# Old retention state of a hybrid attention/retention step: from eight full matmuls a head to four with 32 stationary columns

## The chip, the cores and the metric

One Trainium2 chip, one program on all 8 NeuronCores, no traffic between the cores. The metric is the device time in microseconds of the slowest core. Before the change it is 772.79 us, the median of 3 runs (772.01 to 774.0).

## What is computed

One layer of a streaming encoder on 1024 prompt tokens and 64 sample tokens (next frames of a running stream), width 1024, all in fp32: forgetting attention (16 heads), retention (4 heads, key width 256, value width 512), gates, projections and an MLP. The change is in the retention of the sample tokens. The reference's line for one chunk is

```python
o = jnp.einsum('bhnm,bmhv->bnhv', s, vf) + jnp.einsum('bnhk,hn,bhkv->bnhv', qf, q_dec, state)
```

The first term comes from the tokens of the chunk itself. The second is the old state's part: the rotated query of a sample token, times a decay that grows with its position, times the state of the head (256 x 512) that the stream brought along. For a prompt token the state is zero, so it has no second term.

## The kernel before, in words

Each core owns 128 prompt tokens and 8 sample tokens (OWN_P, OWN_S), M = 136 columns, and computes everything for these; keys and values it needs of all tokens. It is written by hand for the five engines with semaphores: the order of the program text is the order of each engine's queue.

Weights come through a ring of 5 slots of 512 KB each (one "unit", 128 x 1024 fp32), loaded by SyncE's queue (line 436) in the fixed order of the list UNITS (lines 75 to 115). A load waits until its slot is spent, which TensorE or, for the weights that are split in two parts, VectorE says. A unit is 8 blocks of 128x128, and the helper `unit` (line 1346) makes 8 fp32 matmuls of it, block stationary, 136 or 256 columns moving, accumulated in one PSUM bank. The profile shows each fp32 matmul as two records, and a weight load with each.

The stages around the change, on TensorE:

- Keys, scores and gates (lines 1485 to 1496). Head by head, key products (L1370), scores of the own queries (L1471), sample scores (L1478) and the gates' units (L1353 with h_own). Scores, sample scores and gates share PSUM banks 6 and 7 in turns; `shared_bank(use)` waits until the use before the last has been read (semaphore bank_free), which VectorE says: for a gate, ScalarE applies the sigmoid (L665) and VectorE multiplies into sg (L1014). The last three gates and the sample scores of head 3 end this stage.
- The history products (L1507, L1517, "attend"), 8 steps. Rather than computing values and then weighing them, the kernel weighs the input rows with the scores (sh) and with the keys (kdh), one block of 128 input columns a step; the value weights come after. Rows are loaded by ScalarE's queue (steps 0 and 1) and by SyncE's (the others, line 458). VectorE scales results out of PSUM (lines 1057 to 1060), splits rows in two parts (L1037) and rebuilds h, the normalised input (lines 1053 to 1071); ScalarE works between these.
- The y stage (lines 1528 to 1560). Per head, 4 value units times sh give y, 4 x 128 value columns by 136 tokens, in banks 3 to 6. For head 0 the same units times kdh also give the new state. The old state is one more unit per head: its 8 blocks are stationary, and the moving side is qd, the decayed queries as 136 columns, of which POOL sets the 128 of the prompt tokens to zero (lines 527 to 529). For heads 1 to 3 this comes first (`start`), for head 0 last, since its queries are turned into qd only then. VectorE copies y out of PSUM (lines 1104 and 1120), ScalarE squares it, VectorE adds the squares, TensorE sums over partitions (L1527), and VectorE normalises and applies the gates.
- Then two query units, the value tiles of the attention (L1592), and the rest of the layer.

The decayed queries themselves are made early, by one product on VectorE (L993, qd_own).

Of the kernel before, what the change touches and what calls it, by code (L numbers as in the profile page):

```python
# [26 lines left out]
P = 128  # L27
# [14 lines left out]
WARM = 17  # L42
BANK = 512
HF, DF = 16, 64
PAIRS = HF // 2
# [36 lines left out]
U_KR += _units(RET, 2)  # L82
U_G += _units(RET, 6)
U_VS = [_units(RET, 1)]
U_V = _common("V", 1)
# [4 lines left out]
U_VS[0] += _units(RET, 1)  # L90
U_VS[0][0:0] = _units(RET, 1)
U_K = _common("K", 1)
U_VS += [_units(RET, 1 + NV) for _ in range(HR - 1)]
GA_FIRST = 4
# [82 lines left out]
B_RT = 2 * HR  # L177
B_SCORES = B_RT + 2
KD_BANK = 3

# [27 lines left out]
def memory(nc):  # L208
# [34 lines left out]
    assert at[0] >= x_end  # L243
    place("qd_own", [P, 2 * HR, OWN_S]); place("sg", [P, HR * NV, M])
    side = at[0]
# [11 lines left out]
    rs_at = at[0]  # L257
    place("rs", [P, TOK])
    c_end = at[0]
    at[0] = side  # L260
    place("hf", [P, 2, TILES + 1, P])
# [11 lines left out]
    place("state", [P, NV, 2 * P]); place("state_t", [P, NV, P]); place("y_step", [P, M])  # L273
    place("qd", [P, 2 * HR, M])
    assert at[0] <= s_end
# [46 lines left out]
def build(nc, ins, outs):  # L322
# [25 lines left out]
    v_s_zeroed = sem("v_s_zeroed")  # L348
    cs_loaded, q_prods, q_rotated, qd_ready = sem("cs_loaded"), sem("q_prods"), sem("q_rotated"), sem("qd_ready")
    k_prods, k_rotated = sem("k_prods"), sem("k_rotated")  # L350
    c_done, table_loaded, table_ready = sem("c_done"), sem("table_loaded"), sem("table_ready")
    s_rounded, s_split = sem("s_rounded"), sem("s_split")
    kd_rounded, kd_split, qd_own_ready = sem("kd_rounded"), sem("kd_split"), sem("qd_own_ready")
    sigmoids = sem("sigmoids")
    rows_loaded = sems("rows_loaded", 2)
    hf_rounded, hf_split = sem("hf_rounded"), sem("hf_split")
    sh_done, kdh_done, sh_taken, kdh_taken = sem("sh_done"), sem("kdh_done"), sem("sh_taken"), sem("kdh_taken")
    old_added = sem("old_added")
    state_t_loaded, state_taken, state_out = sem("state_t_loaded"), sem("state_taken"), sem("state_out")
# [60 lines left out]
    group_gain = lambda o: mem["gains"][:, 3 * DC + o:3 * DC + o + 1]  # L420
    half = lambda a: slice(a * DF, (a + 1) * DF)
    pair_blocks = lambda g, t: (HOME[2 * g, t], HOME[2 * g + 1, t])
    v_tile = lambda g, t, m: (lambda lo, hi: mem["v"][:, lo:hi + 1:hi - lo, :, m, :])(*pair_blocks(g, t))
    probs = lambda a: mem["probs1" if a else "probs0"]
    LAST_Y = U_VS[HR - 1][NV]
    K_DONE = lambda p, s: NS * (2 * HR + p) + s + 1
# [4 lines left out]
    @block.sync  # L431
    def _(sp):
        def load(u):
            if u >= RING:
                sp.wait_ge(spent[slot_of(u)], u // RING)
            sp.dma_start(ring(u), ins["w_ret" if UNITS[u] == RET else "w_common"][ROW[u]])\
                .then_inc(loaded[slot_of(u)], 16)

        def load_x(c):
            sp.dma_start(mem["x"][:, c, :], ins["x_t"][c]).then_inc(x_loaded[c], 16)  # L440

        def load_piece(q):
            u, n = U_KR[q // 2], q % 2
            sp.dma_start(ring(u)[:, n * D // 2:(n + 1) * D // 2], ins["w_ret"][u, :, n * D // 2:(n + 1) * D // 2])\
                .then_inc(loaded[slot_of(u)] if n else w_piece[q // 2], 16)

        load_piece(0)
        sp.dma_start(mem["gains"][:], ins["gains"]).then_inc(norm_consts, 16)
        for c in range(1, DC):
            load_x(c)  # L450
            if c % 2 and c < DC - 1:
                load_piece(c // 2 + 1)
        for u in range(U_KR[2], U_G[-1] + 1 + RING):
            load(u)
# [5 lines left out]
        for u in range(U_G[-1] + 1 + RING, len(UNITS)):  # L460
# [12 lines left out]

    @block.gpsimd
    def _(pool):
        pool.wait_ge(squared, DC)
        for name in ("cos", "sin"):
# [48 lines left out]
        pool.dma_start(mem["state_t"][:].rearrange("p v n -> p (v n)"), ins["state_t"]).then_inc(state_t_loaded, 16)  # L526
        pool.wait_ge(qd_own_ready, 1)
        nc.gpsimd.memset(mem["qd"][:, :, 0:OWN_P], 0.0).then_inc(qd_ready, 1)
        nc.gpsimd.tensor_copy(mem["qd"][:, :, OWN_P:M], mem["qd_own"][:]).then_inc(qd_ready, 1)

# [3 lines left out]
        for a in range(2):  # L534
            pool.wait_ge(fox_zeroed, 1 + a)
            nc.gpsimd.memset(mem["k_st"][half(1 - a), a, 1, :].bitcast(F32), 0.0).then_inc(fox_zeroed, 1)
        for m in range(2):
            nc.gpsimd.tensor_copy(mem["h_s"][:, :, m, :], mem["h"][:, m, :, SEQ:TOK].bitcast(F32)).then_inc(h_s_ready, 1)
# [344 lines left out]
    def _(dve):  # L883
# [108 lines left out]
        dve.wait_ge(q_rotated, 2)  # L992
        nc.vector.tensor_tensor(mem["qd_own"][:], mem["q_rot"][:, :, OWN_P:M], mem["q_dec"][:], ALU.mult).then_inc(qd_own_ready, 1)  # L993
        rest(3)
# [52 lines left out]
        gates(HR - 1)  # L1047
        weigh_sample(HR - 1)
        hf_rest(1)

# [4 lines left out]
        for f in range(DC):  # L1055
# [7 lines left out]
            if f + 2 < DC:  # L1063
                hf_rest(f + 2)
            if f >= 1:
                h_split_again(f - 1)
# [30 lines left out]
        for i in range(HR):  # L1097
            for v in range(NV):
                o = NV * i + v
                if i == 0:  # L1100
                    rest(SPLIT.index((U_V[0:2] + U_ZF + U_K[0:1])[v]))
                wait_done(dve, U_VS[i][1 + v])
                if i:
                    nc.vector.tensor_copy(mem["y"][:, o, :], bank(3 + v, M)).then_inc(y_taken, 1)
                else:
                    b = (7, 2)[v % 2]
# [6 lines left out]
                if v == 1 and i >= 1:  # L1113
                    normalise(i - 1)
            for v in range(NV) if i == 0 else ():
                if v < NV - 1:
                    dve.wait_ge(old_added, v + 1)
                else:
                    wait_done(dve, U_VS[0][0])
                nc.vector.tensor_copy(mem["y"][:, v, :], bank(3 + v, M)).then_inc(y_taken, 1)  # L1120
        pair(HR - 1)
# [217 lines left out]
    def _(pe):  # L1339
# [156 lines left out]
        sample_scores(HR - 1)  # L1496


        pe.wait_ge(s_split, 2 * HR)
# [9 lines left out]
        for f in range(DC):  # L1509
            if f >= 2:  # L1510
# [6 lines left out]
            mm(bank(2 + f % 2, P + HR * OWN_S, 2 * P), mem["hf"][:, f % 2, TILES, :], mem["kds"][:], start=True, stop=True)\  # L1517
                .then_inc(kdh_done, 1)
            attend(f, bank(f % 2, (HR - 1) * P), 2, HR + 1).then_inc(sh_done, 1)


        pe.wait_ge(kdh_taken, 3 * DC)
        def y_sum(i):
            pe.wait_ge(y_summed, i + 1)
            if i >= 1:
                pe.wait_ge(y_corrected, 2 * i)
            mm(bank(0, M), mem["ones"][:], mem["sum_y"][:, 0, :], start=True, stop=True).then_inc(y_total, 1)  # L1527
        for i in range(HR):
            state = U_VS[i][0]

            def old_state(start, stop):
                wait_loaded(pe, state)
                for v in range(NV):
                    if i >= 1:
                        pe.wait_ge(y_taken, NV * (i - 1) + v + 1)
                    for a in range(2):
                        last = mm(bank(3 + v, M), ring(state)[:, a * DV + v * P:a * DV + (v + 1) * P],  # L1537
                                  mem["qd"][:, 2 * i + a, :], start=start and a == 0, stop=stop and a == 1)
                    if stop and v < NV - 1:
                        last.then_inc(old_added, 1)  # L1540
                last.then_inc(spent[slot_of(state)], 1)
            if i:
                old_state(True, False)
            if i:
                pe.wait_ge(sh_taken, DC)
            for v in range(NV):
                u = U_VS[i][1 + v]
                last = unit(u, bank(3 + v, M), lambda c: mem["sh"][:, c, i, :], start=i == 0, stop=i > 0)
                if i:
                    last.then_inc(spent[slot_of(u)], 1)  # L1550
                if i == 0:
                    b = (7, 2)[v % 2]
# [3 lines left out]
                if v == 1 and i >= 1:  # L1556
                    y_sum(i - 1)
            if not i:
                pe.wait_ge(qd_ready, 2)
                old_state(False, True)  # L1560
        for o in range(2):
# [347 lines left out]
```

## Time and profile before

| | |
|---|---|
| runs | 772.79 us median of 3 (772.01 to 774.0) |
| profiled execution | 770.93 us; span of its slowest core (core 0) 769.1 us |
| spans of the other cores | 765.6 to 768.3 us |
| granted TensorE clock | 0.997 to 0.999 of full on all cores |
| busy on core 0 | PE 98%, weight loads 97%, VectorE 43%, ScalarE 27%, GpSimd 11% |
| chain that ended last | PE 93%, DMA 4%, VectorE 2%, ScalarE 1% |
| transfers | 118.07 MB, mean 154 GB/s |

The span runs from a core's first to its last instruction; the execution's own time adds what lies around it, 1.8 us here. PE is TensorE's matmuls and PEld its weight loads, which overlap them, so both can be near 100%.

### The profile page before, as it was taken

Reading aid. Unit: us, or ns where it says so; the run is one execution under the profiler, and the core shown is the slowest. Engines: PE = TensorE matmul, PEld = TensorE weight load, DVE = VectorE, ACT = ScalarE, POOL = GpSimd, SP = SyncE. Lnnn points to the kernel's source line nnn. Section 1 sums busy time; section 2 is a strip of 40 time slices with the busy share of each in tenths; the row PEclk is TensorE's granted clock in tenths of the full one; section 3 lists DMA queues with packets and bytes.
Section 4 is the critical chain, followed back from the end, with each engine's and each line's share of the span. In section 5 each row is a group of like instructions: output and inputs, shape, how many; then the busy total and the mean of one; then the engine's idle time right before and its main releaser. Section 6 shows DMA issues by size and latency. Waiting matters only on the chain.

```text
span 769.1 us, 13395 instructions; the slowest of 8 cores (765.6 to 769.1 us)
## 1 busy us (share of the span) xinstructions
PE 756.8 (98%) x5719; PEld 747.5 (97%) x5719; DVE 329.2 (43%) x677; ACT 206.2 (27%) x412; POOL 87.8 (11%) x103
## 2 busy tenths in 40 slices
PE   9989999999999999999999999999999999999996
PEld 9989999999999899999999999999999999999996
DVE  5855313245785353334555644555433134332011
ACT  6711101022322122222444433435223301111000
POOL 0343323320001022001101101011020000000000
PEclk9999999999999999999999999999999999999999
DMA  8781525163204782384012112110146698888983
GB/s 267 240 263 55 140 81 159 62 197 100 85 32 145 257 281 83 114 281 131 4 55 68 59 53 66 55 60 17 49 140 204 220 289 275 291 279 278 293 284 129
DMA packets 33435, 118.07 MB, mean 154 GB/s; under 512 B 4296, under 2 KB 4872, under 8 KB 33376
## 3 DMA queue, kind: packets, MB, share of 16 engines
q1 hardware_dynamic: 30384, 109.01, 43.8%
q0 software_dynamic: 2272, 6.26, 2.5%
q10 hardware_dynamic: 720, 1.95, 1.0%
q8 instruction: 46, 0.75, 0.4%
q14 instruction: 13, 0.11, 0.0%
HBM read 114.76 MB, written 2.43 MB: 152 GB/s over the span
## 4 chain that ended last, share of the span: by engine, by line
PE 93%; DMA 4%; DVE 2%; ACT 1%; SPq 0%; issue 0%; DVEq 0%
PE psum L1353 39%; PE psum L1370 22%; PE psum L1592 12%; PE psum L1507 7%; DMA ring<-in_w_ret 2%; PE psum L1660 2%; PE psum L1471 2%; PE psum L1649 2%; DMA x<-in_x_t 1%; DVE rs L905 1%; PE psum L1642 1%; PE psum L1598 1%; PE psum L1639 1%; PE psum L1537 1%; PE psum L1710 1%; PE psum L1732 0%
## 5 line engine op out<-in xcount | busy, mean ns | idle before, releaser
L1370 PE MATMUL psum<-h,wk 128*128 128x384 f32 (+1 forms) x576 | 97.5, 329 | 0.0
L1370 PEld LDWEIGHTS psum<-h,wk 128*128 128x128 f32 x576 | 96.7, 188 | 0.3
L1592 PE MATMUL psum<-wv,h 128*128 128x256 f32 (+1 forms) x768 | 95.6, 284 | 0.0
L1353 PE MATMUL psum<-h_own,ring 128*128 128x136 f32 x768 | 92.6, 279 | 2.7 <-DMA ring<-in_w_ret 2.7
L1353 PEld LDWEIGHTS psum<-h_own,ring 128*128 128x128 f32 x768 | 90.7, 190 | 3.5 <-DVE q_raw L944 3.1
L1592 PEld LDWEIGHTS psum<-wv,h 128*128 128x128 f32 x768 | 93.4, 188 | 0.0
L1370 PE MATMUL psum<-h,w_hi 128*128 128x384 f32 (+1 forms) x288 | 70.7, 329 | 0.0
L1353 PE MATMUL psum<-u,ring 128*128 128x136 f32 x512 | 59.6, 279 | 0.0
L1353 PEld LDWEIGHTS psum<-u,ring 128*128 128x128 f32 x512 | 59.5, 190 | 0.0
L1353 PE MATMUL psum<-h,ring 128*128 128x136 f32 x480 | 55.9, 279 | 0.0
L1353 PEld LDWEIGHTS psum<-h,ring 128*128 128x128 f32 x480 | 55.7, 190 | 0.0
L1370 PEld LDWEIGHTS psum<-h,w_hi 128*128 128x128 f32 x288 | 50.5, 188 | 0.2
L1370 PE MATMUL psum<-h,w_lo 128*128 128x384 f32 (+1 forms) x144 | 47.1, 327 | 0.0
L568 POOL CAST k_st<-k_st 64x1024 fp32r<-64x1024 f32 x16 | 16.6, 1041 | 210.9 <-ACT k_st L758 210.4
L1507 PE MATMUL psum<-s_hi,hf_hi 128*128 128x384 f32 (+1 forms) x128 | 40.6, 317 | 0.0
L1180 DVE TENSOR_TENSOR k_st<-psum,k_st 64x384 fp32r<-64x384 f32 (+1 forms) x48 | 24.5, 511 | 35.3 <-ACT k_st L758 34.2
L1507 PE MATMUL psum<-s_hi,hf_lo 128*128 128x384 f32 (+1 forms) x128 | 39.6, 310 | 0.0
L1507 PE MATMUL psum<-s_lo,hf_hi 128*128 128x384 f32 (+1 forms) x128 | 39.6, 309 | 0.0
L758 ACT ACTIVATE k_st<-psum 64x384 fp32r<-64x384 f32 (+1 forms) x48 | 21.6, 451 | 57.3 <-PE psum L1370 56.7
L1353 PE MATMUL psum<-sh,ring 128*128 128x136 f32 x256 | 31.4, 279 | 1.5 <-DMA ring<-in_w_ret 1.5
L1353 PEld LDWEIGHTS psum<-sh,ring 128*128 128x128 f32 x256 | 30.7, 190 | 1.9 <-DMA ring<-in_w_ret 1.7
L1353 PE MATMUL psum<-ob,ring 128*128 128x136 f32 x256 | 30.2, 280 | 0.0
(264 smaller groups left out, 1106.0 us busy)
## 6 DMA issues: line engine op xcount, KB each, us to landing
ring<-in_w_common SPq DMA_DIRECT2D x125, 512.0 KB, 4.9
ring<-in_w_ret SPq DMA_DIRECT2D x66, 512.0 KB, 5.4
x<-in_x_t SPq DMA_DIRECT2D x7, 544.0 KB, 11.1
hf<-in_x_rows SPq DMA_DIRECT2D x6, 576.0 KB, 4.3
table<-in_table POOLq DMA_DIRECT2D x4, 512.0 KB, 3.9
hf<-in_x_rows ACTq DMA_DIRECT2D x2, 576.0 KB, 6.5
ring<-in_w_ret SPq DMA_DIRECT2D x4, 256.0 KB, 9.2
cos<-in_cos POOLq DMA_DIRECT2D x1, 544.0 KB, 4.2
```

The source lines that it names most:

```text
L568: nc.gpsimd.tensor_copy(mem["k_st"][half(a), a, 0, :], mem["k_st"][half(a), a, 1, :].bitcast(F32))\
L758: nc.scalar.activation(mem["k_st"][half(a), a, 1, t0:t0 + w], bank(s, w)[half(a)], ACT.Copy)\
L905: nc.vector.tensor_tensor(mem["rs"][:], mem["rs"][:] if c >= 2 else mem["sq"][:, 0, :], mem["sq"][:, c % 2, :], ALU.add)\
L1180: nc.vector.tensor_tensor(mem["k_st"][half(1 - a), a, 0, t0:t0 + w], bank(s, w)[half(a)], mem["k_st"][half(a), a, 1, t0:t0 + w].bitcast(F3 ...
L1353: last = mm(out, w[:, c * P:(c + 1) * P], rhs(c), start=start and c == 0, stop=stop and c == DC - 1)
L1370: last = mm(out, a[:, c, :], mem["h"][:, b, c, t0:t0 + w], start=(c == 0 and m == 0), stop=(c == DC - 1 and m == 2))
L1471: last = mm(bank(b, P, t * P), mem["k_rot"][:, a, t0:t0 + P], mem["q_rot"][:, 2 * i + a, 0:OWN_P], start=a == 0, stop=a == 1)
L1507: last = mm(out, a, b, start=(t == 0 and m == 0), stop=(t == TILES - 1 and m == 2))
L1537: last = mm(bank(3 + v, M), ring(state)[:, a * DV + v * P:a * DV + (v + 1) * P], mem["qd"][:, 2 * i + a, :], start=start and a == 0, stop= ...
L1592: last = mm(bank(b, n), mem["h"][:, k, c, t * P:(t + 1) * P], mem["wv"][:, a, c, 0:n], start=(c == 0 and m == 0), stop=(c == DC - 1 and m ...
L1649: last = nc.tensor.transpose(bank(3 + 2 * a + t // 4, P, (t % 4) * P), mem["e"][:, a, t * P:(t + 1) * P], mem["ident"][:])
L1660: last = mm(bank(7, 2 * P, 2 * P * a), mem["v"][:, HOME[p, t], a].rearrange("p m n -> p (m n)"), probs(a)[:, t].rearrange("p m n -> p (m n ...
```

## The change

The roles are swapped. The state becomes the moving side (256 columns, half of a head's 512), and the decayed queries of one key half become 32 stationary columns. The queries are laid out in a tile qd of 128 x 2 x 128 with head h's 8 columns at 32h and zeros elsewhere. A window of 32 columns that starts at 24i then holds head i's 8 queries at columns 8i to 8i+7 and zeros elsewhere. So all four heads accumulate in one bank, each in rows of its own. The four products of a head (two value halves times two key halves) go to the four quarters of the bank's 128 partitions.

This stands directly behind the last sample scores. The bank is copied to SBUF by VectorE (old_rows), and in the second history step two matmuls with a selection matrix (sel_old) turn it, adding the two key halves, into `old`: value columns on partitions, per head 8 tokens. VectorE copies that too. In the y stage no state product is left; y is copied out in two instructions, 128 prompt columns plain and 8 sample columns with `old` added. Head 0's y is copied as soon as each of its four banks is done. The four state units stand in the ring's order behind the gates (U_ST). POOL clears qd at the very start instead of in the y stage, and its copies of h_s wait for the last copy of y.

```diff
+U_ST = _units(RET, HR)
 U_VS = [_units(RET, 1)]
...
-U_VS[0][0:0] = _units(RET, 1)
 U_K = _common("K", 1)
-U_VS += [_units(RET, 1 + NV) for _ in range(HR - 1)]
+U_VS += [_units(RET, NV) for _ in range(HR - 1)]
...
+B_OLD = B_SCORES + 3 * HR + HR * NV
...
     def _(sp):
...
-        for u in range(U_KR[2], U_G[-1] + 1 + RING):
+        for u in range(U_KR[2], U_ST[-1] + 1 + RING):
             load(u)
...
     def _(pool):
+        nc.gpsimd.memset(mem["qd"][:], 0.0).then_inc(qd_zeroed, 1)
...
-        pool.wait_ge(qd_own_ready, 1)
-        nc.gpsimd.memset(mem["qd"][:, :, 0:OWN_P], 0.0).then_inc(qd_ready, 1)
-        nc.gpsimd.tensor_copy(mem["qd"][:, :, OWN_P:M], mem["qd_own"][:]).then_inc(qd_ready, 1)
...
+        pool.wait_ge(y_taken, NV * HR)
         for m in range(2):
             nc.gpsimd.tensor_copy(mem["h_s"][:, :, m, :], mem["h"][:, m, :, SEQ:TOK].bitcast(F32)).then_inc(h_s_ready, 1)
...
-        nc.vector.tensor_tensor(mem["qd_own"][:], mem["q_rot"][:, :, OWN_P:M], mem["q_dec"][:], ALU.mult).then_inc(qd_own_ready, 1)
+        dve.wait_ge(qd_zeroed, 1)
+        nc.vector.tensor_tensor(mem["qd"][:].rearrange("p a (h n) -> p h a n", n=QUARTER)[:, :, :, 0:OWN_S],
+                                mem["q_rot"][:, :, OWN_P:M].rearrange("p (h a) n -> p h a n", a=2),
+                                mem["q_dec"][:].rearrange("p (h a) n -> p h a n", a=2), ALU.mult).then_inc(qd_ready, 1)
+        by_half = mem["ident"][:].rearrange("p (s a n) -> p s a n", a=2, n=QUARTER)
+        nc.vector.tensor_tensor(mem["sel_old"][:], by_half[:, :, 0, :], by_half[:, :, 1, :], ALU.add)
...
         weigh_sample(HR - 1)
+        wait_done(dve, U_ST[-1])
+        nc.vector.tensor_copy(mem["old_rows"][:], bank(shared(B_OLD), VW)).then_inc(bank_free, 1)
         hf_rest(1)
...
             if f + 2 < DC:
                 hf_rest(f + 2)
+            if f == 1:
+                dve.wait_ge(old_turned, 1)
+                nc.vector.tensor_copy(mem["old"][:].rearrange("p k s h n -> p (k s h n)"), bank(shared(B_OLD + 1), P))\
+                    .then_inc(bank_free, 1)
...
-                wait_done(dve, U_VS[i][1 + v])
-                if i:
-                    nc.vector.tensor_copy(mem["y"][:, o, :], bank(3 + v, M)).then_inc(y_taken, 1)
-                else:
+                wait_done(dve, U_VS[i][v])
+                nc.vector.tensor_copy(mem["y"][:, o, 0:OWN_P], bank(3 + v, OWN_P))
+                dve.wait_ge(bank_free, B_OLD + 2)
+                nc.vector.tensor_tensor(mem["y"][:, o, OWN_P:M], bank(3 + v, OWN_S, OWN_P), mem["old"][:, v % 2, v // 2, i, :], ALU.add)\
+                    .then_inc(y_taken, 1)
+                if i == 0:
...
         sample_scores(HR - 1)

+        pe.wait_ge(qd_ready, 1)
+        b = shared_bank(B_OLD)
+        for i in range(HR):
+            u = U_ST[i]
+            wait_loaded(pe, u)
+            for side in range(2):
+                for a in range(2):
+                    c0 = a * DV + side * VW
+                    last = mm(bank(b, VW)[quarter(2 * side + a)], mem["qd"][:, a, i * (QUARTER - OWN_S):i * (QUARTER - OWN_S) + QUARTER],
+                              ring(u)[:, c0:c0 + VW], start=i == 0, stop=i == HR - 1)
+            last.then_inc(spent[slot_of(u)], 1)
...
+            if f == 1:
+                b = shared_bank(B_OLD + 1)
+                pe.wait_ge(bank_free, B_OLD + 1)
+                for k in range(2):
+                    last = mm(bank(b, DF, k * DF), mem["old_rows"][:, k * P:(k + 1) * P],
+                              mem["sel_old"][:].rearrange("p s n -> p (s n)"), start=True, stop=True)
+                last.then_inc(old_turned, 1)
             attend(f, bank(f % 2, (HR - 1) * P), 2, HR + 1).then_inc(sh_done, 1)
...
-            def old_state(start, stop):
-                wait_loaded(pe, state)
-                for v in range(NV):
-                    if i >= 1:
-                        pe.wait_ge(y_taken, NV * (i - 1) + v + 1)
-                    for a in range(2):
-                        last = mm(bank(3 + v, M), ring(state)[:, a * DV + v * P:a * DV + (v + 1) * P],
-                                  mem["qd"][:, 2 * i + a, :], start=start and a == 0, stop=stop and a == 1)
...
-            if not i:
-                pe.wait_ge(qd_ready, 2)
-                old_state(False, True)
```

## Rows read from the trace of the kernel before

**Rows 1.** The page's busy line of core 0, with the span above it.
```profile
span 769.1 us, 13395 instructions; the slowest of 8 cores (765.6 to 769.1 us)
...
PE 756.8 (98%) x5719; PEld 747.5 (97%) x5719; DVE 329.2 (43%) x677; ACT 206.2 (27%) x412; POOL 87.8 (11%) x103
```

**Rows 2.** The page's chain that ended last, shares by engine.
```profile
PE 93%; DMA 4%; DVE 2%; ACT 1%; SPq 0%; issue 0%; DVEq 0%
```

**Rows 3.** The chain by time, core 0, 171 to 300 us: start, length, what.
```profile
171.31 0.33 PE psum L1478 x4
...
174.68 0.27 PE psum L1517 x2
...
226.31 4.21 PE psum L1507 x24
230.52 21.23 PE psum L1353 x128
251.74 1.87 PE psum L1537 x16
...
253.63 7.25 DMA ring<-in_w_ret
...
264.90 1.85 PE psum L1537 x16
266.75 3.71 PE psum L1353 x32
...
288.14 11.91 PE psum L1592 x95
```

**Rows 4.** Waits of PE from 100 to 300 us, cores 0 and 3.
```profile
core 0 of [0, 1, 2, 3, 4, 5, 6, 7], span 769.1 us
...
PE psum L1353 <- DMA ring<-in_w_ret: 1.5, 1, 1.5
...
core 3 of [0, 1, 2, 3, 4, 5, 6, 7], span 768.3 us
...
PE psum L1353 <- DMA ring<-in_w_ret: 0.4, 1, 0.4
```

**Rows 5.** Durations in ns (min/median/max), first and last start; last row by form.
```profile
L1478 PEld LDWEIGHTS psum<-q_rot,k_rot x16: 132/138/138, 70.1 to 171.4; 128*64 128x64 f32 x16
L1478 PE MATMUL psum<-q_rot,k_rot x16: 202/203/224, 70.1 to 171.4; 128*64 128x8 f32 x16
...
L1709 PE MATMUL psum<-k_s,qb x16: 217/246/275, 590.8 to 595.4; 128*128 128x64 f32 x16
...
L1353 PE MATMUL psum<-kdh,ring 128*128 128x256 f32 x64 | 14.5, 379 | 0.0
```

**Rows 6.** Timeline of VectorE behind the last gate.
```profile
171.66 0.36 DVE L1014 SCALAR_TENSOR_TENSOR sg<-sg,gains,psum 128x136 f32<-128x136 f32 x1 [1.50 <-ACT sg L665]
```

**Rows 7.** Timeline of SyncE's queue; the ring's landing times, 150 to 262 and at 169 us.
```profile
158.50 2.18 SPq L436 DMA_DIRECT2D ring<-in_w_ret  x2
...
167.63 0.33 SPq L436 DMA_DIRECT2D ring<-in_w_ret  x1
169.49 0.33 SPq L436 DMA_DIRECT2D ring<-in_w_common  x1
...
DMA to landing us min/median/max: 3.7/5.5/8.3
...
DMA to landing us min/median/max: 4.5/4.5/4.5
```

**Rows 8.** VectorE: end of the history loop (timeline), and mean ns of two forms.
```profile
229.60 0.24 DVE L1060 TENSOR_SCALAR sh<-psum,gains 128x32 f32<-128x32 f32 x1
...
L1108 DVE COPY state<-psum 128x128 f32<-128x128 f32 x4 | 1.2, 290 | 8.8 <-PE psum L1353 8.8
...
L1008 DVE TENSOR_TENSOR kds<-psum,tab_s 64x8 f32<-64x8 f32 x3 | 0.4, 150 | 0.0
```

**Rows 9.** Waits of the weight loads from 280 to 290 us.
```profile
PEld psum L1527 <- DVE sum_y L1080: 0.2, 1, 0.2
```

More of the change, by code:

```diff
@@ L43 @@
 BANK = 512
+QUARTER = 32
 HF, DF = 16, 64
@@ L243, in memory @@
     assert at[0] >= x_end
-    place("qd_own", [P, 2 * HR, OWN_S]); place("sg", [P, HR * NV, M])
+    place("sel_old", [P, 2, QUARTER]); place("sg", [P, HR * NV, M])
     side = at[0]
@@ L258, in memory @@
     place("rs", [P, TOK])
+    old_at = at[0]
+    place("qd", [P, 2, P])
     c_end = at[0]
+    at[0] = old_at
+    place("old_rows", [P, VW])
+    at[0] = old_at
+    place("old", [P, 2, 2, HR, OWN_S])
     at[0] = side
@@ L273, in memory @@
     place("state", [P, NV, 2 * P]); place("state_t", [P, NV, P]); place("y_step", [P, M])
-    place("qd", [P, 2 * HR, M])
     assert at[0] <= s_end
@@ L348, in build @@
     v_s_zeroed = sem("v_s_zeroed")
-    cs_loaded, q_prods, q_rotated, qd_ready = sem("cs_loaded"), sem("q_prods"), sem("q_rotated"), sem("qd_ready")
+    cs_loaded, q_prods, q_rotated, qd_zeroed = sem("cs_loaded"), sem("q_prods"), sem("q_rotated"), sem("qd_zeroed")
     k_prods, k_rotated = sem("k_prods"), sem("k_rotated")
@@ L352, in build @@
     s_rounded, s_split = sem("s_rounded"), sem("s_split")
-    kd_rounded, kd_split, qd_own_ready = sem("kd_rounded"), sem("kd_split"), sem("qd_own_ready")
+    kd_rounded, kd_split, qd_ready = sem("kd_rounded"), sem("kd_split"), sem("qd_ready")
     sigmoids = sem("sigmoids")
@@ L357, in build @@
     sh_done, kdh_done, sh_taken, kdh_taken = sem("sh_done"), sem("kdh_done"), sem("sh_taken"), sem("kdh_taken")
-    old_added = sem("old_added")
+    old_turned = sem("old_turned")
     state_t_loaded, state_taken, state_out = sem("state_t_loaded"), sem("state_taken"), sem("state_out")
@@ L421, in build @@
     half = lambda a: slice(a * DF, (a + 1) * DF)
+    quarter = lambda j: slice(j * QUARTER, (j + 1) * QUARTER)
     pair_blocks = lambda g, t: (HOME[2 * g, t], HOME[2 * g + 1, t])
@@ L424, in build @@
     probs = lambda a: mem["probs1" if a else "probs0"]
-    LAST_Y = U_VS[HR - 1][NV]
+    LAST_Y = U_VS[HR - 1][NV - 1]
     K_DONE = lambda p, s: NS * (2 * HR + p) + s + 1
@@ L459, in _ @@
                 .then_inc(rows_loaded[f % 2], 16)
-        for u in range(U_G[-1] + 1 + RING, len(UNITS)):
+        for u in range(U_ST[-1] + 1 + RING, len(UNITS)):
             load(u)
@@ L1114, in _ @@
                     normalise(i - 1)
[L1115 to L1120, printed above, removed]
         pair(HR - 1)
@@ L1527, in y_sum @@
             mm(bank(0, M), mem["ones"][:], mem["sum_y"][:, 0, :], start=True, stop=True).then_inc(y_total, 1)
+        pe.wait_ge(bank_free, B_OLD + 2)
         for i in range(HR):
-            state = U_VS[i][0]
-            def old_state(start, stop):
-                wait_loaded(pe, state)
-                for v in range(NV):
-                    if i >= 1:
-                        pe.wait_ge(y_taken, NV * (i - 1) + v + 1)
-                    for a in range(2):
-                        last = mm(bank(3 + v, M), ring(state)[:, a * DV + v * P:a * DV + (v + 1) * P],
-                                  mem["qd"][:, 2 * i + a, :], start=start and a == 0, stop=stop and a == 1)
[L1539 to L1544, printed above, removed]
+            if i == 1:
                 pe.wait_ge(sh_taken, DC)
             for v in range(NV):
-                u = U_VS[i][1 + v]
-                last = unit(u, bank(3 + v, M), lambda c: mem["sh"][:, c, i, :], start=i == 0, stop=i > 0)
+                u = U_VS[i][v]
+                if i >= 1:
+                    pe.wait_ge(y_taken, NV * (i - 1) + v + 1)
+                last = unit(u, bank(3 + v, M), lambda c: mem["sh"][:, c, i, :])
                 if i:
                     last.then_inc(spent[slot_of(u)], 1)
-                if i == 0:
+                else:
                     b = (7, 2)[v % 2]
@@ L1867 @@
         s0 = state.reshape(HR, 2, P, DV)[heads][:, halves]
-        vs = [[s0[i].transpose(1, 0, 2).reshape(1, P, D), _tiles(wide(vr))[NV * i:NV * i + NV]] for i in range(HR)]
-        vs = [np.concatenate(v if i else v[::-1], 0) for i, v in enumerate(vs)]
+        states = s0.transpose(0, 2, 1, 3).reshape(HR, P, D)
         wb = own(w_branch[D:].reshape(HR, DV, D)[heads].reshape(HR * DV, D))
@@ L1874 @@
         w_ret = own(np.concatenate([first, keys[2:3], q, keys[3:4], g[:5], keys[4:6], g[5:10], keys[6:], g[10:],
-                                    *vs, _tiles(wb)], 0))
+                                    states, _tiles(wide(vr)), _tiles(wb)], 0))
         x = own(np.concatenate([xp[tok_p], xs[tok_s]], 0))
```

## The prediction

> **What bounds the kernel.** I read the busy line first: TensorE's matmuls fill 756.8 of the 769.1 us span [rows 1]. The chain that ended last is 93% PE [rows 2], so an edit counts by the PE time it takes away or adds, and by waits of PE; work elsewhere counts when PE comes to wait for it. Then I read the chain in order of time over the three stages that the change touches [rows 3]. An fp32 matmul leaves two records, so "x16" there are the 8 matmuls of one head's old state. PE goes from the last gate (171.31) over the sample scores to the history products (171.64 to 230.52) and into the y stage without a gap, and in the y stage it loses one piece to a transfer. The waits say how much: 1.5 us on core 0, the slowest, and 0.4 us on core 3, which is 0.8 us behind it in span [rows 4]. The time of the kernel is that of the slowest core, so a stall that goes from core 0 alone is worth 0.8 us and no more.
>
> **Removed on PE.** Per head, 8 fp32 matmuls (16 records) of a 128x128 block of the state against 136 columns, of which 128 are zeros: 1.87 us, then 1.85 [rows 3]. Four heads: 1.87 + 3 x 1.85 = **-7.42 us**, all on the chain.
>
> **Added on PE: the state products.** Per head 4 fp32 matmuls of 256 moving columns, 16 in all, 32 records. The price of 256 fp32 columns is in the same stretch: head 0 has 4 units of 136 columns (32x is 3.71 us, so 1.855 for a unit) and 4 units of 256 columns, together 21.23 us [rows 3]; a unit of 256 is (21.23 - 7.42) / 4 = 3.45 us, a matmul 0.432, a record 0.216. One behind another, 16 x 0.432 = 6.90 us: the change would save almost nothing here, since it halves the count and doubles the columns. What differs is the array: 32 stationary columns, and the four matmuls of a head land on four different quarters of PSUM's partitions. No row of this kernel has two neighbours in different quarters, so whether they run beside each other has to be bounded: above by 6.90 (one by one), below by four at a time, 4 x 0.432 = 1.73. In between: the two records of one matmul need the same quarter with other weights, so they follow each other; PE starts in order, so only the second record of one can lie beside the first of the next. That makes 0.216 per matmul, 16 x 0.216 = 3.46. I take **+3.46**: it needs no more than that separate quarters are separate, and keeps both orders. The Trainium skill's page "TensorE: Matmul & The Clock Gate" (Part 3, The mechanism) says that matmuls on different tiles of the array run concurrently while they start and end in program order, and gives 2.38x for three column tiles of 32; by its span model (a duration plus 4 ns for each further tile, an estimate with the 0.432 above) the 16 would take some 1.8 us and the sum below would be 1.7 us lower. No row here shows it; rival 2 is this rule.
>
> Weight loads do not bind: even with 64 stationary columns the sample scores leave a record every 0.33 / 4 = 0.083 us [rows 3], though a load lasts 138 ns and a matmul 203 ns [rows 5], so they overlap in a narrowed array too. Both switches of shape lie within those 0.33 us, so I charge nothing for them; bound: up to 0.1 us each.
>
> **Added: a wait in front.** The new bank use is one of the two shared ones and needs the last gate's bank back. PE is there at 171.64; VectorE's gate product, behind ScalarE's sigmoid, runs 171.66 to 172.02 [rows 6]. **+0.38 us**. Before, nothing took this bank next. Behind the waiting PE stand the state and history products; VectorE needs nothing of PE for that gate, so it doesn't grow.
>
> **Transfers of the four state units.** They now stand in SP's queue behind the gates' weights and take the issues of the next four ring loads: the second of the pair at 158.50, one behind it, and those at 167.63 and 169.49 [rows 7]. The one of 169.49 took 4.5 us to land [rows 7]: the last state unit is there at 174.0. At 0.86 us a head PE needs it at 172.02 + 3 x 0.86 = 174.6: no wait, 0.6 us to spare. Four at a time would need it at 173.3 and wait 0.7 us. The load of the five y-stage units, and the rows for the third step behind them in SP's queue, move 3 to 4 us later; those rows are wanted only once the first history step is through, 7.3 us a step, so it costs nothing. If this cover went, a step would start up to 1 us late.
>
> **Turning the result.** Two fp32 matmuls of 64 columns on 128 stationary ones, inside the second history step. Bounds: 0.27 each is what 160 columns cost there [rows 3]; the sample attention's 64-column ones stand in 8 pairs with 256-column ones, first to last start 4.7 us for 7.5 pairs [rows 5], so 0.63 - 0.43 = 0.20. **+0.40 us**; upper 0.54.
>
> **VectorE** gets, in the history stage, a 128x256 copy ahead of the second split of rows, and a 128x128 copy (290 ns) in the second step [rows 8]. That loop runs close behind PE: its last product ends at 229.84 (229.60 + 0.24) [rows 8], and PE enters the y stage at 230.52, which is 0.68 us of cover. The copy takes 0.3 us of it; the turning matmuls move PE away by 0.4. So nothing, but this is the thinnest cover of the change: gone, it costs up to 0.3 us. In the y stage each of 16 copies of 136 columns becomes one of 128 (290 ns, hardly less) and an addition of 8 (150 ns, as the small product of kds) [rows 8]. Only the last is on the path: PE already waits 0.2 us for the sum of the last head [rows 9]. **+0.15 us**. The masks at the start, the strided decay product and the selection sum fall where PE has key products to run. POOL loses a memset and a copy in the y stage; its copies of h_s wait for the last y copy, 0.3 us behind the unit it waited for already, and its state output and small loads queue behind them. h_s is read by the ninth value tile only: 8 tiles of 24 records, 0.125 us each, 24 us behind 288.14 [rows 3]: nothing.
>
> **The stall in the y stage.** A head now starts on its four units without a fifth of state in front. The unit that was late on core 0 had one load just ahead of it and one just behind; the first load issued after head 0 has none ahead and three units (5.6 us) to land in. The ring's landing times are 3.7 to 8.3, median 5.5 [rows 7], so a remnant is possible. I count the stall as gone from core 0: **-0.8 us** for the slowest core; bounds 0 (it stays or moves to another core) and -1.0.
>
> **Sum**: -7.42 + 3.46 + 0.38 + 0.40 + 0.15 - 0.80 = **-3.8 us**. The profiled execution took 770.9 us (span 769.1, 1.8 around it), so 767.1 for such a one; it lies 1.9 below the median of the runs, 772.79, from which I predict: **769.0 us**. A measurement of this kernel can tell about 0.3%, 2.3 us, from no change.
>
> **Rivals.**
> 1. *The quarters don't run beside each other.* Then 6.90 replaces 3.46: -0.4, **772.4 us**, no change. For it: wherever this trace has long rows of matmuls, records of one shape follow each other at a fixed pace (0.116 us for 136 columns, 0.216 for 256), and none shows two at once. Against: none of them had separate quarters either. This is the case in which the change doesn't do what it says. Chance 0.37.
> 2. *Four at a time*: 1.73 plus the 0.7 wait for the last unit, 2.4 for 3.46: -4.9, **767.9 us**. Against: two records per matmul need the same quarter. Chance 0.15. The page's span model, above, is this case.
> 3. *Slower: neighbours in different quarters drain each other*. Then each of the 32 records costs its full duration, 379 ns for 256 columns [rows 5], 12.1 us, and +4.8: **777.6 us**; with an exposed weight load of about 0.11 each, 15.6 and 781. The same page states that a weight load overlaps running matmuls only when the row group differs, or into a background buffer; all four quarters share their row groups, so its first half would give this. The sample scores' 0.083 us a record against 203 ns speak against it [rows 3, 5], but they stay in one quarter group. It decides from 0.29 us a record on: 32 x 0.29 = 9.3, 2.4 us over break-even. Chance 0.08.
>
> The forecast keeps 0.38; 0.02 is for what I don't see, such as the history loop falling behind.
>
> **How the numbers follow.** Faster by over 0.3%: forecast and rival 2, 0.53. Within 0.3%: rival 1 nearly whole, 0.37. Slower: 0.10. The range runs from rival 2 less the spread of a median (767.9 - 0.6 = 767.3) to rival 1 with the stall kept and both shape switches charged (772.4 + 0.8 + 0.2 = 773.4, and 0.2 for the turning matmuls and the copy), 773.6. Cases of both signs don't hold most of the chance; the forecast's own range is 768.2 to 770.2.
>
> **What would show it.** In the profile after: the state products' 32 records between the last sample score and the first history product; their stretch is 3.5 us (forecast), 6.9 (rival 1), 2.4 (rival 2), 12 or more (rival 3). A PE gap of 0.4 us at their start, released by VectorE's gate product. The second history step longer by 0.4 us. No PE wait for the ring in the y stage on core 0. The last y sum's wait 0.2 us grown to about 0.35. The prediction is wrong if the stretch starts late because of the ring, or if the history stage grows by more than 0.5 us because the rows or VectorE's copies come late.

## The result, and the profile after

Measured beside each other, the changed kernel takes 0.9964 of the time of the kernel before (95% interval 0.9952 to 0.9976): of 774.62 us, the median of before in that comparison, 2.8 us less (1.9 to 3.7). The median of the changed kernel is 772.79 us; that the kernel before had the same figure as its median of 3 is chance. Forecast were 3.8 us less. So the sign is right, the size is a quarter below the forecast, and 3.8 lies just outside the interval. (In runs where one die's clock is low the times are 15 to 110 us longer; both medians count them, the ratios use the others, and the stage times below, where no other clock is named, only cores whose mean granted clock is above 0.99.)

First the page of the changed kernel, its span, busy line and chain. The chain no longer is 93% PE as in [rows 2] but 84%: VectorE has grown from 2% to 6%.

```profile
span 769.2 us, 13361 instructions; the slowest of 8 cores (763.4 to 769.2 us)
...
PE 753.5 (98%) x5691; PEld 742.1 (96%) x5691; DVE 330.5 (43%) x696; ACT 205.9 (27%) x412; POOL 86.4 (11%) x102
...
PE 84%; DVE 6%; DMA 6%; ACT 2%; issue 1%; SPq 1%; DVEq 0%
```

The span of this execution is no shorter than before (769.1). That says little: its slowest core, core 7, reaches the last scores 1.6 us later than core 7 did before, of which its input was 0.3 us late and a ring load near 50 us another 1.3. What the change does is read from stages of each core, between starts of records: from the last sample score (S) to the first history product (H), from there to the first y product (Y), from there to the core's end. The means over 8 cores, in us:

```text
                  S to H   H to Y   Y to end   S to end
before             0.13    58.79     537.19     596.1
changed            3.61    60.06     529.92     593.6
difference        +3.48    +1.27      -7.27      -2.5
```

The timeline of core 7 of the changed kernel shows S to H (start, length, engine, line, what, and in brackets the idle time before and its releaser):

```profile
173.73 0.40 PE L1492 MATMUL psum<-q_rot,k_rot 128*64 128x8 f32 x4
...
174.15 0.36 DVE L1026 SCALAR_TENSOR_TENSOR sg<-sg,gains,psum 128x136 f32<-128x136 f32 x1 [1.50 <-ACT sg L672]
...
174.61 1.69 PE L1520 MATMUL psum<-ring,qd 128*32 128x256 f32 x24 [0.48 <-issue]
175.65 0.16 PEld L1520 LDWEIGHTS psum<-ring,qd 128*32 128x32 f32 x8 [0.46 <-DMA ring<-in_w_ret]
176.91 0.16 PEld L1520 LDWEIGHTS psum<-ring,qd 128*32 128x32 f32 x8 [1.10 <-DMA ring<-in_w_ret]
176.92 0.64 PE L1520 MATMUL psum<-ring,qd 128*32 128x256 f32 x8 [0.62 <-DMA ring<-in_w_ret]
```

PE waits 0.48 us in front of the first product, until VectorE's gate product has ended (174.15 + 0.36 = 174.51). Then three heads (24 records) take 1.69 us with a wait in them, and the last head, alone, 0.64 us for eight records of 0.379. So the records lie beside each other. Before the last head PE waited 0.62 us for the ring.

The chain by time of the same core goes through the history stage like this:

```profile
177.56 3.05 PE psum L1532 x24
...
180.91 7.87 DMA hf<-in_x_rows
188.80 1.07 ACT hf_hi L680
189.89 1.22 DVE hf_lo L1049
...
195.26 0.95 ACT hf_hi L680
196.24 1.23 DVE hf_lo L1049
197.47 0.20 DVE old L1081
...
238.00 0.17 DVE sh L1074
...
238.22 25.20 PE psum L1367 x160
```

The rows of the third step, issued at 180.91, land 7.87 us later (before: 3.7 to 4.4 on the eight cores). From there not PE but VectorE and ScalarE in turn set the pace, for 50 us, and PE waits at the y stage for VectorE's last scaling. PE's waits from 100 to 300 us, cores 7 and 0:

```profile
core 7 of [0, 1, 2, 3, 4, 5, 6, 7], span 769.2 us
...
PE psum L1367 <- DVE sh L1074: 1.3, 1, 1.3
PE psum L1520 <- DMA ring<-in_w_ret: 0.6, 1, 0.6
...
core 0 of [0, 1, 2, 3, 4, 5, 6, 7], span 769.1 us
...
PE psum L1520 <- DMA ring<-in_w_ret: 2.0, 1, 2.0
```

Over the eight cores the wait for the ring in front of the last state unit is 0 to 2.0 us, and the wait for VectorE at the y stage 0 to 1.3. Only core 3 still waits for the ring in the y stage (0.6).

### The profile page after: what moved, and what is told of

It is laid out like the page before. It is cut to its first block, busy times and chain, and to the rows that moved or that the text cites. A ratio compares the mean times of both kernels' runs of the same rounds, so it can differ in the third digit from the quotient of the medians.

```text
span 769.2 us, 13361 instructions; the slowest of 8 cores (763.4 to 769.2 us)
## 1 busy us (share of the span) xinstructions
PE 753.5 (98%) x5691; PEld 742.1 (96%) x5691; DVE 330.5 (43%) x696; ACT 205.9 (27%) x412; POOL 86.4 (11%) x102
## 4 chain that ended last, share of the span: by engine, by line
PE 84%; DVE 6%; DMA 6%; ACT 2%; issue 1%; SPq 1%; DVEq 0%
PE psum L1367 38%; PE psum L1384 22%; PE psum L1609 12%; PE psum L1677 2%; DMA ring<-in_w_ret 2%; PE psum L1485 2%; PE psum L1666 2%; DMA x<-in_x_t 2%; DVE h_sum L1089 1%; DVE h_sum L1086 1%; DVE rs L912 1%; PE psum L1659 1%; DMA hf<-in_x_rows 1%; DMA ring<-in_w_common 1%; PE psum L1615 1%
## 5 line engine op out<-in xcount | busy, mean ns | idle before, releaser
L1367 PE MATMUL psum<-u,ring 128*128 128x136 f32 x512 | 59.6, 279 | 0.0
```

The lines of the kernel that those rows point to most:

```text
L1367: last = mm(out, w[:, c * P:(c + 1) * P], rhs(c), start=start and c == 0, stop=stop and c == DC - 1)
```

## The experiments

**e1, e9: the changed kernel again**, as the thing to compare with on each chip.

> The changed kernel once more, for comparison on one chip with the three beside it. Theory A (what its first profile showed): four quarters run beside each other, the last state units are late by 0.3 to 2.0 us, and the history stage (first history product to first y product) takes 59.3 to 60.7 us instead of 58.8, because the rows of the third step land 7 to 8 us after their issue instead of 4 and VectorE's loop then sets the pace. Ratio to before 0.995 to 0.998.

> The changed kernel beside the two below on one chip. Theory A: from the last product of the last scores to the first y product 68.6 to 71.5 us, ratio to before 0.995 to 0.998.

e1 to e4 share a chip and have no ratio, so they are read by their stages on the cores above 0.99, and by the spans below. On six such cores of e1, S to end is 593.2 us, and 593.6 in e9, against 593.6 in the first profile. One core of e1 left the range expected for H to Y, with 61.5 us. e9's ratio is 0.9967 (0.9944 to 0.9991); two of its cores left the range expected for the stretch from the last scores to the first y product (start to start), with 68.4 and 72.3 us. The landing of the third step's rows and H to Y go together over all these cores but two, which come below: 6.3 and 59.2, 6.4 and 59.3, 6.8 and 59.6, 7.2 and 60.0, 7.6 and 60.4, 7.9 and 60.7, 8.6 and 61.5. Up to about 6.4 us the landing is free; each further tenth is paid in full: H to Y is the landing plus 52.9 us on every one of these cores above 6.4.

**e2, e7: the rows ahead of the ring loads.** One edit, in SyncE's queue:

```diff
-        for u in range(U_KR[2], U_ST[-1] + 1 + RING):
+        for u in range(U_KR[2], U_ST[-1] + 2):
             load(u)
         for f in range(2, DC):
...
+            if f < 2 + RING - 1:
+                load(U_ST[-1] + f)
```

> SP's queue only: the four ring loads whose slots the state products free are issued one by one behind the rows of history steps 3 to 6, instead of all ahead of them. Theory A: the rows of the third step land about 4.3 us after their issue, PE no longer waits for VectorE's last scaling at the y stage, and the history stage shrinks from a mean of 60.0 us over the cores to about 59.3 (58.8 plus 0.4 for turning): 0.8 us less, ratio to before about 0.9955. Rival B (VectorE's extra copy alone sets the loop back): the rows land early but the history stage stays at 59.8 or more and the wait at the y stage stays.

> e2 once more, to compare the times: 1.5 us less than the changed kernel from the last sample score to the end, as in e2's trace; ratio to before 0.994 to 0.996.

On core 7 of e2 the chain by time stays on PE through the stage:

```profile
177.64 0.64 PE psum L1522 x8
178.28 3.04 PE psum L1534 x24
...
188.93 0.39 PE psum L1550 x4
189.32 7.13 PE psum L1534 x48
...
233.40 4.21 PE psum L1534 x24
237.61 7.59 PE psum L1369 x50
```

The rows land 3.4 to 4.1 us after their issue on its six cores above 0.99, H to Y is 59.2 us on every one (58.8 and 0.4 for turning, which stands there as 0.39), and S to end is 592.0 in the mean, against 593.2 for e1 on the same chip and 596.1 before. Rival B is out: the copy on VectorE is still in this kernel. e7 was timed on a chip whose eight cores all ran at 0.94 of the clock: 0.9968 (0.9956 to 0.998), landing 3.5 to 4.4, H to Y 59.2 to 59.4. So the stage came as expected and the ratio did not: 0.994 to 0.996 was expected, and it is no better than the changed kernel's elsewhere. On that chip, e6 below, with the rows still behind, had 59.8 to 61.3 us from H to Y.

**e3, e10, e6: the copy of the turned state on ScalarE**, with the rows ahead (e3, e10) and with them behind (e6).

```diff
# VectorE, in step f
-            if f == 1:
-                dve.wait_ge(old_turned, 1)
-                nc.vector.tensor_copy(mem["old"][:].rearrange("p k s h n -> p (k s h n)"), bank(shared(B_OLD + 1), P))\
-                    .then_inc(bank_free, 1)
# ScalarE, in step f behind hf_hi(f + 2)
+            if f == 1:
+                act.wait_ge(old_turned, 1)
+                nc.scalar.activation(mem["old"][:].rearrange("p k s h n -> p (k s h n)"), bank(shared(B_OLD + 1), P), ACT.Copy)\
+                    .then_inc(bank_free, 1)
```

> As e2, and the copy of the turned state out of PSUM is made by ScalarE behind its split of rows in the second history step instead of by VectorE. Theory A: as e2 within 0.2 us, for VectorE's loop had 0.68 us of cover before and the copy takes 0.2 to 0.3 of it. Rival B: only here does the wait at the y stage go, and the history stage falls to 59.3.

> The changed kernel with only the copy of the turned state moved from VectorE to ScalarE; the rows of the third step stay behind the four ring loads. Theory A: the rows land 6.5 to 8.5 us after their issue, and the history stage is 59.5 to 61.5 us as in the changed kernel, less 0.2 for the copy. Rival B: it is 59.3 on every core.

> e3 once more, timed. Theory A: from the last scores to the first y product 67.8 to 68.4 us at full clock, 1.3 us less than the changed kernel's mean; ratio to before 0.993 to 0.996.

With the rows early the copy is free wherever it stands: e3 has H to Y 59.2 like e2, and S to end 592.1. With the rows late, moving it gives back 0.2 us and no more: e6 has landings of 7.1 to 8.6 us and waits for VectorE of 0.4 to 1.8 us on all cores, and its H to Y is the landing plus 52.7 us, where the changed kernel has 52.9. e10's ratio is 0.9957 (0.9941 to 0.9973). It missed its stretch: from the last scores to the first y product 68.2 to 69.4 us, mean 68.7, where 67.8 to 68.4 was expected, because it waited 0.3 to 1.4 us for the ring at the state products.

**e4: no quarters.** All products go to the first quarter as one accumulation; the old state's part of the sample outputs is not computed as such.

```diff
-                    last = mm(bank(b, VW)[quarter(2 * side + a)], ...
-                              ring(u)[:, c0:c0 + VW], start=i == 0, stop=i == HR - 1)
+                    last = mm(bank(b, VW)[quarter(0)], ...
+                              ring(u)[:, c0:c0 + VW], start=i + side + a == 0, stop=i + side + a == HR + 1)
```

> All sixteen state products go to the first quarter of the bank's partitions, as one accumulation; the old state's part of the sample outputs is then not computed as such. Theory A: nothing runs beside anything, 16 x 0.432 = 6.9 us instead of some 2.6 (0.64 per head with all loaded), the late units are hidden, so the stretch from the last sample score to the first history product grows from 3.6 to about 7.4 us, +3.8 us for the kernel less what the late units cost, ratio to before about 1.001. Rival C (the speed comes from 32 stationary columns, not from the quarters): the stretch stays at 3.6 us.

The chain by time of core 5:

```profile
169.13 0.48 issue
169.62 7.07 PE psum L1520 x32
176.68 3.05 PE psum L1532 x24
```

Same shapes, same loads, same durations of single records (379 ns), and 7.07 us for the four heads instead of four times 0.64. So the quarters, not the 32 columns, carry the gain; rival C is out. (The edit also makes one accumulation of four. Separate accumulations within one quarter were not run.) S to H is 7.7 us, S to end 596.9: 0.8 us more than before. And H to Y is 59.2 here with SyncE's queue unchanged, the rows landing after 4.3 to 5.1 us: slower state products spread the four ring loads. It is the speed of the state products that crowds the rows.

**e5: banks of their own** (4 and 5) for the products and the turned state, instead of the two shared with the gates.

```diff
-        b = shared_bank(B_OLD)
+        pe.wait_ge(k_prods, NS * HR)
+        b = 4
...
-                b = shared_bank(B_OLD + 1)
+                b = 5
```

> The changed kernel with the state products in bank 4 and the turned result in bank 5, which VectorE has emptied of the last keys by then, instead of the two banks shared with the gates. Theory A: the wait for the last gate's bank (0.5 us in front of the first state product) goes. But the state units are late, so part of it comes back as a longer wait for the ring: the stretch from the last sample score to the first history product shrinks by 0.5 us on cores where the ring is not waited for, and by nothing where it is waited for by more than 0.5. Rival D (the 0.5 us is the switch of the array's shape, or something else in front): it stays on every core.

The 0.48 us in front is gone on every core, so it was the bank and not a switch of shape; rival D is out. S to H is 2.2 to 2.4 us on the four cores that have the ring ready, 2.9 to 4.2 on the others. (This chip granted 0.94 in the mean, and 0.81 to 0.87 to those four in this stretch; e6, on the same chip and with the shared bank, has 2.9 us on its cores at 0.81 to 0.90.) The price of all four heads with the ring ready and the clock at 1.00 is on core 6 of e2, chain by time:

```profile
171.77 0.33 PE psum L1494 x4
172.10 0.48 issue
172.58 1.93 PE psum L1522 x32
174.51 3.04 PE psum L1534 x24
```

1.93 us, 0.121 per matmul, against the 0.432 that one takes alone.

**e8, e11: spread.** On top of e3, the products of heads 0 to 2 each stand behind one of the last three gates, with their units there in the ring, in bank 4.

```diff
-U_G += _units(RET, 6)
-U_ST = _units(RET, HR)
+U_G += _units(RET, 4)
+U_ST = _units(RET, 1)
+U_G += _units(RET, 1)
+U_ST += _units(RET, 1)
+U_G += _units(RET, 1)
+U_ST += _units(RET, HR - 2)
...
                 unit(U_G[o], bank(b, M), h_own).then_inc(spent[slot_of(U_G[o])], 1)
+                if i == HR - 1:
+                    old_state(o - GATES[i][0])
```

> The state products of heads 0 to 2 each behind one of the last three gates, those of head 3 behind the last sample scores, in bank 4; rows ahead of the ring loads and ScalarE's copy as in e3. Theory A: neither the gate's bank nor the ring is waited for by more than 0.5 us, the products of a head cost 0.5 to 0.64 us wherever they stand, so the part from the start of the last gates to the first history product costs 2.6 instead of 3.2 us, and the kernel is 0.5 to 1 us faster than e3; ratio to before 0.993 to 0.995. Rival E (each block of narrow products costs a refill on both sides): no gain over e7, as there are four blocks instead of one.

> e8 once more, where its cores ran below full clock in the stretch in question. Theory A: with the gates at 1.855 us each and the four blocks at 0.57, the stretch from the last scores to the first y product is 67.6 us at full clock, 0.6 us less than in e10. Rival E: 68.2 or more.

e8 ran on the chip at 0.94, with a ratio of 0.9975 (0.9964 to 0.9987) where 0.993 to 0.995 was expected. That is no gain over e7 on the same chip, as rival E said: from the last scores to the first y product both have 69.0 us in the mean. But there only one core of e7 waited for the ring (0.4 us), so spreading had little to win. In e11, the chain by time of core 7:

```profile
169.63 1.86 PE psum L1373 x16
171.49 0.57 PE psum L1510 x8
172.06 2.05 PE psum L1373 x16
...
177.30 0.33 PE psum L1498 x4
177.63 0.57 PE psum L1510 x8
```

In this stretch no wait is left, a head costs 0.57 us, and a gate behind such a block 2.05 instead of 1.86. From the last scores to the first y product it is 68.0 to 68.1 us on seven cores (69.4 on the eighth, which waited 1.2 us for the ring), against 68.7 in e10. So both had part of it: the waits went as theory A said, and rival E's refill is there, 0.2 us for each of the two gates that follow a block. Spreading wins the ring waits and nothing else: core 6 of e2, which has all four heads in one block and the ring ready, takes 67.7 us for the same stretch, its bank wait of 0.48 included. In the ratio nothing is left of it: 0.9958 (0.9942 to 0.9974) for e11, 0.9957 for e10.

**The whole kernel, by spans.** The ratios of the changed kernel (0.9967), e10 and e11 on one chip overlap. Every execution also has the span of each core, and those of cores above 0.99 are more and steadier. Their means in us, with the number of cores:

```text
                                  chip of e1 to e4   chip of e9 to e11
before                            768.3 (48)         769.6 (114)
changed (e1, e9)                  764.9 (40)         767.0 (84)
rows first (e2)                   764.3 (46)
rows first, ScalarE (e3, e10)     764.1 (42)         765.4 (50)
spread (e11)                                         765.7 (40)
one quarter (e4)                  768.5 (24)
```

With the rows first the kernel is 0.6 us shorter than the changed one on the first chip (95% interval, by resampling whole executions, 0.3 to 1.0), and with ScalarE's copy as well 1.6 us on the second (1.1 to 2.1). Spread against e10 is +0.3 us (-0.1 to +0.7), no gain; one quarter against before +0.2 (-0.2 to +0.7), no loss either. These are means over cores, not the slowest core that the metric takes.

## Why the prediction was right or wrong

**Removed: right.** Y to end shrank by 7.27 us in the mean of the cores; 7.42 of products less 0.15 at the tail had been forecast, before any stall. Some 0.2 of the 7.27 is stall that went, so the products and the tail gave 7.1. The last y sum's wait grew from 0.2 to 0.3 us, where 0.35 had been expected.

**State products: mechanism mis-sized.** I took two at a time, 0.216 a matmul; with everything loaded they cost 0.121, 1.93 us for all, close to the 1.73 of rival 2. The span model of the Trainium skill ("TensorE: Matmul & The Clock Gate", Part 3, The mechanism) gave some 1.8 us, an estimate that this trace bears out within 0.15. The reason that I gave against it, that the two records of a matmul need the same quarter, cost next to nothing. So this term was too high by 1.5 us. e4 shows the other bound: one at a time is 7.07 us against my 6.90.

**The bank wait: right.** 0.38 forecast, 0.48 on every core, gone in e5.

**Turning: right.** 0.40 forecast, 0.39 on the chain of e2.

**The loads of the state units: wrong in the sum.** The forecast had no wait for them; only its remark on four at a time had one, of 0.7 us. The eight cores waited 0 to 2.0 us, mean 0.8. So S to H was +3.48 us, where the forecast had +3.84 (3.46 + 0.38) by other parts: of the 1.5 us that the quicker products saved, 0.8 went to the ring, 0.1 to the bank, and 0.2 to a block that is broken off and begun again (0.64 us for a head by itself). That the stage came out near the forecast is luck: two errors of opposite sign.

**The rows of the third step: this is the step that failed.** "Those rows are wanted only once the first history step is through, 7.3 us a step, so it costs nothing." They were late by the four ring loads in front of them in the DMA queues, 6.4 to 7.9 us of landing instead of 4 (5.3 on core 0, where PE's own wait had held them back), and H to Y grew by 1.27 us where 0.40 was forecast. It is the second of the two signs that the prediction itself had named for being wrong. My reckoning looked at PE's need of the rows. But between the rows and PE stands the loop of ScalarE and VectorE, and it was already slower than PE: before, VectorE's kdh products from the third step on follow each other at 7.68 us, PE's steps at 7.35:

```profile
193.11 0.48 DVE L1057 TENSOR_SCALAR kdh<-psum,gains 128x256 f32<-128x256 f32 x1
200.79 0.48 DVE L1057 TENSOR_SCALAR kdh<-psum,gains 128x256 f32<-128x256 f32 x1
208.47 0.48 DVE L1057 TENSOR_SCALAR kdh<-psum,gains 128x256 f32<-128x256 f32 x1
```

(timeline of VectorE in the kernel before). A loop that is slower than its consumer never makes up a late start. The 0.68 us of cover that I had read for VectorE's copies was part of the cover for the rows too, and I charged the copies to it and not the rows. The rest of that cover stands in ScalarE's timeline of the same core before, where the rows landed at 179.2:

```profile
179.69 1.05 ACT L673 ACTIVATE hf_hi<-hf 128x1024 fp32r<-128x1024 f32 x1
...
186.55 0.58 ACT L692 ACTIVATE sh<-psum,gains 128x384 f32<-128x384 f32 x1 [0.88 <-PE psum L1507]
```

ScalarE took the rows up 0.5 us after they had landed and waited 0.9 us for PE in the next step; behind that it waits for PE only once more, at the very end of the loop. With the 0.7 at the end and the 0.4 of turning, less 0.2 for the copy, an estimate from these rows is 2.2 us of cover, and 4.2 us of landing plus that is the 6.4 beyond which every tenth was paid. The rows were later than that by 0.4 us and more on six of the eight cores. e2 shows it by one edit: H to Y 59.23, -0.8 us, and S to end 592.0, 4.1 us under before, in place of 2.5; against e1 on the same chip it is 1.2 us. I had "up to 1 us" as the price if the cover went, but at the wrong place in the sum.

**VectorE's copies: right while the rows are early.** Then they cost nothing (e2 against e3). With the rows late the copy in the second step costs its 0.20 us, on the chain of core 7 and in e6.

**The stall in the y stage: right in place, wrong in kind.** It went from core 0, and core 3 has 0.6 (1.1 on one core of e9). But -0.8 us for the slowest core supposed that nothing new would be uneven between the cores. The ring wait at the state units (0 to 2.9 us) is more uneven than what it replaced: S to end spreads over 3.2 us between the cores, where it was 2.1.

**A clock step that no part of the sum had.** On core 0 the wait of 2.0 us had a second price. Windows of core 0 of the changed kernel (busy us and records of PE, PEld, DVE, ACT, POOL, then granted clock, DMA share, GB/s):

```profile
176.00:178.00 2.00, 0.49 (x12) 0.01 (x1) 0.00 (x0) 0.86 (x1) 0.00 (x0) 1.00 0.80 313
178.00:179.00 1.00, 0.47 (x8) 0.16 (x8) 0.00 (x0) 0.00 (x0) 0.00 (x0) 1.00 1.06 324
179.00:180.00 1.00, 1.00 (x9) 0.90 (x6) 0.76 (x2) 0.00 (x0) 0.00 (x0) 0.70 0.90 287
180.00:181.00 1.00, 1.00 (x7) 1.00 (x7) 0.80 (x1) 0.00 (x0) 0.00 (x0) 0.50 1.03 266
181.00:182.00 1.00, 1.00 (x6) 1.00 (x6) 0.00 (x0) 0.00 (x0) 0.00 (x0) 0.50 0.83 258
```

PE was idle for most of 176 to 179, then ran at the lower of its two levels, 0.50 of 2.4 GHz. The first 24 history records took 4.56 us instead of 3.05: 1.5 us more, so the wait of 2.0 us cost PE 3.5 on core 0. The same happened on core 7 of e9 behind a wait of 2.9 us (H to Y 60.7 with rows that landed after 3.6). These are the two cores left out above. But core 2 of e5, which has no bank wait in front, waited as long as core 0 and kept its clock (one row of its PE timeline, and one window in the columns above):

```profile
186.33 0.64 PE L1521 MATMUL psum<-ring,qd 128*32 128x256 f32 x8 [2.01 <-DMA ring<-in_w_ret]
```

```profile
187.00:188.00 1.00, 1.00 (x9) 1.00 (x10) 0.96 (x2) 0.00 (x0) 0.00 (x0) 1.00 0.88 299
```

So the length of this one wait does not settle it, and what does is open here. The Trainium skill ("TensorE: Matmul & The Clock Gate", Part 1, What's actually happening) describes a clock that is halved after idle time and restored by work; the rows of core 0 agree.

**The rivals.** 1, no overlap, is out (e4 shows its price). 2 was right on the quarters and wrong on the total, 4.9 us less. 3, drained neighbours, is out: 32 records of 379 ns pass in 1.93 us, and so do their 32 weight loads of 0.11 us, 3.5 us by themselves. So the first half of what the prediction cited for it from the Trainium skill ("TensorE: Matmul & The Clock Gate", Part 3, The mechanism), a load beside running matmuls only where the row group differs, is not how these behave; the measurement decides. (A slip there: 32 x 0.29 = 9.3 is 2.0 us over the break-even of 7.3, not 2.4.) The chance of 0.53 for "faster by over 0.3%" has the measured value, 0.36%, but the interval (0.24 to 0.48%) reaches over that line to "no change", which had 0.37.

**Together.** For the mean of the cores the terms came to -3.0 us without the stall, and -2.5 was measured with it. State products cheaper than forecast (-1.5) hid most of what the ring, the bank, the broken block and the rows added (+0.8, +0.1, +0.2, +0.9). So the nearness of the total is in part luck.

## What to carry to other kernels

Where several small products take 32 stationary columns or fewer, lay their outputs on different quarters of a bank: here that made 16 fp32 matmuls 3.7 times as fast (7.07 us to 1.93), and without it the swap of the two sides would have gained nothing. Then ask who feeds the faster piece: it was paced by its loads, and by freeing ring slots faster it pushed a burst of loads in front of the one transfer that a later loop started from. For cover, compare the period of the loop behind it with its consumer's: a loop that is already slower makes nothing up, so once its waits are used up it passes every further delay on in full.

## What the runs showed of the hardware

- fp32 matmuls of 128x32 by 256 columns on four quarters: 1.93 us for 16 in a row (0.121 each), 0.57 to 0.64 for four alone; on one quarter 0.44 each. A unit of full width directly behind such a block took 0.2 us longer.
- The weight loads of these 128x32 blocks (0.11 us each) lay beside running matmuls: 32 of them, 3.5 us by themselves, passed within the same 1.93 us.
- A wait of 2.04 us was followed by the lower clock (0.50) and 1.5 us more on one core, one of 2.86 us by the same on another; one of 2.01 us in e5 was followed by neither.
- A 576 KB load of rows, with four ring loads of 512 KB issued shortly before it, landed after 6.3 to 8.6 us (e1, e9 and the first profile; 3.6 to 5.3 on the three cores where PE's wait of 1.6 us and more had spread those loads), and after 3.4 to 4.1 us ahead of them (e2).
